# First norm's channel factors: one row, spread by two products with ones instead of a full load

## The chip, the cores and the metric

The kernel runs on one core of a Trainium2 chip. The metric is the device time of one execution in microseconds; the time before is the median of three runs. The profile is of one execution.

## What is computed

A decoder trunk of two layers over 256 tokens of 1024 channels, all in float32. Each layer is

```
h = rmsnorm(x, norm1_gain[l])
x = x + mixer_block(h, ...)      # one projection, three branches, gates, output projection
h = rmsnorm(x, norm2_gain[l])
x = x + moe_ffn(h, ...)          # 16 experts, two of them for each token
```

and the norm, on which the change bears, is

```
y = xf * lax.rsqrt(jnp.mean(xf * xf, axis=-1, keepdims=True) + RMS_EPS)
return (y * gain.astype(jnp.float32)).astype(x.dtype)
```

The gain is one factor for each of the 1024 channels, the same for every token.

## The kernel before

Tokens lie on the 128 partitions in two tiles (t = 0, 1); the channels lie along the free axis. The factors of the first norm therefore have to stand on every partition: the host repeats them 128 times, and the kernel loads a 128 x 1024 tile, gain_b, of 512 KB (line 434 for the first layer, line 482 for the second, which comes much later, behind weights).

Each engine has its own hand-written program, and semaphores tie them together. At the start SP issues, on one queue and in this order: the first constants (identity, rope frequencies, epsilon; 145 columns, NFIRST), tile 0 of x (512 KB), gain_b, tile 1 of x, four quarters of the first unit of mixer weights (line 441), the layer's parameters, the second unit, the rest of the constants, the third unit. ScalarE issues the positions on its own queue (line 1093).

The norm of layer 0 then runs through all engines. ScalarE squares a tile of x and sums it (line 1131) and takes the root (line 1133). VectorE takes the reciprocal (line 1467) and multiplies x by it and by gain_b, half a tile (512 channels) at a time (line 1488, `normed`); before the first of these it waits for gain_b. TensorE transposes each half tile (line 584, `norm1_transposes`). ScalarE copies it as the high part hT_hi (line 1165), and VectorE subtracts to get the low part hT_lo (line 1494): each matrix product of the mixer is made of three products of high and low parts. The weights are split in the same way, a quarter at a time: high part by ScalarE (line 1116), low part by VectorE (lines 1472 and 1482). With these TensorE starts the value projection (line 604, `first_values`).

While it waits for the norm TensorE multiplies the identity by itself, into a corner of M0 that nobody reads (line 565, `keep_busy`). A float32 product is two instructions on TensorE, a transpose one. VectorE meanwhile prepares rope angles from the positions (lines 1428 to 1446). Each engine works its list in the order written, so that VectorE's list is: angles; reciprocal of tile 0; wait for the factors; two multiplications; reciprocal of tile 1; third multiplication; first low part of h; fourth multiplication; first low part of the weights (line 1472); two more low parts of h; and so on to line 604's second quarter of weights.

M0 and M1 are two PSUM tiles of 128 x 1024. M1 is first used in layer 0 by the gates of the recurrent branch (line 722), long after the norm. Line 815 shows an operation like the added one: it spreads values over the partitions by a product with ones.

Of the kernel before, what the change touches and what calls it, by code (L numbers as in the profile page):

```python
# [24 lines left out]
ALU = mybir.AluOpType  # L25
# [3 lines left out]
P = 128  # L29
# [13 lines left out]
ROPE = 16  # L43
# [82 lines left out]
def columns(widths):  # L126
# [7 lines left out]

LOW = 32
CONST, NCONST = columns([
    ("ident", P), ("freq", ROPE), ("eps", 1), ("mean", 1), ("ones", P), ("before", P), ("gla_mask", P),
    ("band", NPAT * T), ("iota", T + CAP), ("caps", NPASS), ("key4", NG), ("key16", NE),
    ("one", 1), ("router_w", DC * LOW), ("router_b", NE), ("earlier", 16), ("fold", NE)])
NFIRST = CONST["eps"][1]  # L140
PAR, NPAR = columns([
    ("gate_b", 2), ("out_gain", 1), ("conv_w", TAPS * WC), ("conv_b", WC), ("b_a", WC),
    ("b_x", WC), ("lam", WC), ("w_a", WC * P), ("w_x", WC * P), ("q_gain", P), ("k_gain", P),
# [3 lines left out]
def build(nc, x, positions, const, par, gain1, gain2, w_mix, w_gate, w_up, w_down, out):  # L147
    with ExitStack() as ctx:
# [15 lines left out]
        def sem(name):  # L164
            return ctx.enter_context(nc.semaphore(name))
# [32 lines left out]
        gain_b = sb("gain_b", [P, D])  # L198
# [16 lines left out]
        M1 = ctx.enter_context(nc.psum_tensor("M1", [P, 1024], F32))  # L215
# [16 lines left out]
        ident, ones = c("ident"), c("ones")  # L232
        eps, one = c("eps"), c("one")
# [64 lines left out]
        consts_in, more_consts_in, pos_in, x_out = sem("consts_in"), sem("more_consts_in"), sem("pos_in"), sem("x_out")  # L298
        x_in = [sem(f"x_in{t}") for t in range(NT)]
        quarter = [sem(f"quarter{n}") for n in range(PIECES)]  # L300
        gain1_in = sem("gain1_in")
        par_in, gain2_in = sem("par_in"), sem("gain2_in")
        setup_step, setup_act, rope_ready = sem("setup_step"), sem("setup_act"), sem("rope_ready")
        pairs_known = sem("pairs_known")
# [15 lines left out]
        xn_ready, rinv_ready = Signal("xn_ready", 2 * NT), Signal("rinv_ready", NT)  # L320
# [107 lines left out]
        def _(sp):  # L428
            x_tiles = x.rearrange("b (t p) d -> p (b t) d", p=P)
            sp.dma_start(cst[:, 0:NFIRST], const[:, 0:NFIRST]).then_inc(consts_in, 16)  # L430
            for t in range(NT):
                sp.dma_start(xs[:, t, :], x_tiles[:, t, :]).then_inc(x_in[t], 16)
                if t == 0:
                    sp.dma_start(gain_b[:, :], gain1[0]).then_inc(gain1_in, 16)

            def mixer_unit(l, k):
                slot = k % MIX_RING
# [14 lines left out]
            start = 0  # L452
            for l in range(DEPTH):
# [72 lines left out]
                start = end  # L526
# [9 lines left out]
            for half in range(2):  # L536
                for t in range(NT):
# [5 lines left out]
                    cols = slice(half * 512, (half + 1) * 512)  # L543
# [8 lines left out]
        def _(pe):  # L552
            mm = nc.tensor.matmul
# [8 lines left out]
            def keep_busy(n):  # L562

                for _ in range(n):
                    mm(M0[:, 768:768 + P], ident, ident, start=True, stop=True)

            start = 0
            for l in range(DEPTH):
# [111 lines left out]
                            between(n)  # L680

                if l == 0:
                    keep_busy(6)
                    pe.wait_ge(x_in[0], 16)
                    keep_busy(2)
                else:
                    keep_busy(6)
                pe.wait_ge(rms_sd.sem, rms_sd.at(l, 1))
# [13 lines left out]
                for cc in range(DC):  # L702
                    for k, part in enumerate((hT_hi, hT_lo)):
                        g = cc % 4 * LOW
                        last = mm(M0[g:g + LOW, 512:512 + T], low[:, cc, :], part[:, cc, :].bitcast(F32),
                                  start=cc < 4 and k == 0, stop=cc >= 4 and k == 1, skip_group_check=True)
# [4 lines left out]
                for g in range(2):  # L711
                    last = mm(M0[:, g * T:(g + 1) * T], prm[:, a + g * P:a + (g + 1) * P],
                              h0(0, T), start=True, stop=True)
# [24 lines left out]
                for g in range(2):  # L738
                    for t in range(NT):
                        for hh in range(2):  # L740
                            cols = slice(g * T + t * P, g * T + (t + 1) * P)
                            last = mm(M1[:, (hh * 4 + g * 2 + t) * P:(hh * 4 + g * 2 + t + 1) * P],
                                      k_inv[hh * DK:(hh + 1) * DK, cols], q_dec[hh * DK:(hh + 1) * DK, cols],
                                      start=True, stop=True)
                last.then_inc(gsc_ps.sem, 1)
                pe.wait_ge(lru_sig.sem, lru_sig.at(l, 2))
                for i in range(4):
                    last = nc.tensor.transpose(M0[:, i * P:(i + 1) * P], k_dec[:, i * P:(i + 1) * P], ident)
# [7 lines left out]
                for n in (0, 2, 1):  # L756
                    b = (n % 2) * CH
                    for g in range(2):
                        col = (512 if n % 2 == 0 else 0) + (n // 2 * 2 + g) * P
                        for hh in range(2):  # L760
                            kd = kdT[b:b + CH, (g * 2 + n // 2) * P + hh * DK:(g * 2 + n // 2) * P + (hh + 1) * DK]
                            vv = va[b:b + CH, (n // 2) * 512 + (2 * g + hh) * DV:(n // 2) * 512 + (2 * g + hh + 1) * DV]
                            last = mm(M0[hh * DK:(hh + 1) * DK, col:col + DV], kd, vv, start=True, stop=True)
# [29 lines left out]
                for b in range(NT * HG):  # L793
                    last = mm(M0[:, b:b + 1], gsq[:, b * P:(b + 1) * P], c("mean"), start=True, stop=True)
# [19 lines left out]
                for i in range(2):  # L814
                    last = mm(M0[:, i * 512:(i + 1) * 512], ones, gsq[:, i * 512:(i + 1) * 512],
                              start=True, stop=True)
# [90 lines left out]
                for cc in range(WC):  # L907
                    parts = parts_of(piece0 + cc, hT_hi, hT_lo)
                    for t in range(NT):
                        if cc == 0:  # L910
                            open_slot(J_OUT + t)
                        last = out_product(t, cc, parts)
# [4 lines left out]
                for t in range(NT):  # L917
                    for cc in range(WC, DC):
                        last = out_product(t, cc, parts_of(piece0 + cc, hT_hi, hT_lo))
# [8 lines left out]
                for t in range(NT):  # L928
                    pe.wait_ge(parts_sb.sem, parts_sb.at(l, t + 1))
                    last = mm(M1[:, 512 + t * NE:512 + (t + 1) * NE], lparts[t], c("fold"), start=True, stop=True)  # L930
# [155 lines left out]
                start = end  # L1086
# [3 lines left out]
        def _(act):  # L1090
            A = nc.scalar.activation

            act.dma_start(pos_i[:, :], positions.rearrange("b (t p) -> p (b t)", p=P),
                          allow_slow_non_contiguous=True).then_inc(pos_in, 16)
            act.wait_ge(consts_in, 16)
            start = 0
            for l in range(DEPTH):
# [208 lines left out]
                for i in range(len(GATE_JOBS)):  # L1306
                    kind, n, half = GATE_JOBS[i]
                    j = J_G + i
                    s = i - 2
                    if 0 <= s < STEPS:  # L1310
                        h, t = s // NT, s % NT
# [18 lines left out]
                    if kind == "g":  # L1330
# [4 lines left out]
                        if n == 1:  # L1335
                            before = J_G + GATE_JOBS.index(("p", 0, half))
# [65 lines left out]
                start = end  # L1402
# [11 lines left out]
        def _(dve):  # L1414
# [33 lines left out]
            start = 0  # L1448
            for l in range(DEPTH):
# [36 lines left out]
                def normed(t, half):  # L1486
                    cols = slice(half * 512, (half + 1) * 512)
                    v.scalar_tensor_tensor(out=xn[:, t, cols], in0=xs[:, t, cols], scalar=rinv[:, t:t + 1],
                                           in1=gain_b[:, cols], op0=ALU.mult, op1=ALU.mult).then_inc(xn_ready.sem, 1)

                def first_hT_low(t, half):
                    dve.wait_ge(hT_hi_ready.sem, hT_hi_ready.at(l, 2 * t + half + 1))
# [3 lines left out]
                                    ALU.subtract).then_inc((hT_lo_half.sem, taken[t].sem)[half], 1)  # L1496

                inverse_rms(0, 0)
                dve.wait_ge(gain1_in, 16 * l + 16)
                normed(0, 0)  # L1500
                normed(0, 1)
                inverse_rms(0, 1)
# [560 lines left out]
```

## Time and profile before

| | us |
|---|---|
| median of three runs | 1106.08 |
| lowest and highest | 1105.96, 1106.47 |
| span of the profiled execution, first to last instruction | 1104.6 |
| TensorE busy | 1083.6 |
| VectorE busy | 570.7 |
| ScalarE busy | 469.6 |

Of the profiled execution the page gives the span alone; the times of the runs also hold what lies around it. A row of a timeline gives the start and the length of an instruction or of a run of equal ones (x16 is sixteen), its engine and line, what it writes from what it reads, and in brackets how long the engine stood before it and what ended that. PE is TensorE's products, PEld its weight loads, DVE is VectorE, ACT is ScalarE, and SPq and ACTq are the issues of transfers.

### The profile page before, as it was taken

To read this page: it belongs to the slowest core of one execution; us is meant where nothing else is said; L and a number is where in the kernel's file an instruction comes from. 1 tells how busy PE (TensorE), PEld (TensorE's weight loads), DVE (VectorE), ACT (ScalarE), POOL (GpSimd) and SP (SyncE) were. 2 spreads that over 40 slices of the span, in tenths; PEclk is the share of its full clock that TensorE was granted. 3 is DMA by queue.
4 is the path that set the end of the run, shared out by engine and by line. 5 is a ranking of instruction groups with operands and counts; after the bars stand their busy time and mean duration, and the time that the engine had idled before them with its cause. 6 is when DMAs were issued, how large, how long until landed. Compare 5 with 4: busy or idle time off the path is not lost.

```text
span 1104.6 us, 14482 instructions
## 1 busy us (share of the span) xinstructions
PE 1083.6 (98%) x5868; PEld 752.5 (68%) x5868; DVE 570.7 (52%) x911; ACT 469.6 (43%) x758; POOL 2.6 (0%) x5
## 2 busy tenths in 40 slices
PE   8999999999999999999999999999999999999997
PEld 6998888888886344434379988888888753444433
DVE  6669774656565123323277687745665542323222
ACT  5677666565543001011166857656655410010101
POOL 0000000000000000000000000000000000000000
PEclk9999999999999999999999999999999999999999
DMA  9545544253786999999964354452349779999996
GB/s 373 231 153 186 196 152 152 85 220 153 314 363 238 427 429 428 428 428 428 421 270 182 128 195 152 166 214 86 145 164 392 306 296 428 428 428 428 426 429 271
DMA packets 24243, 313.15 MB, mean 284 GB/s; under 512 B 3184, under 2 KB 3312, under 8 KB 5744
## 3 DMA queue, kind: packets, MB, share of 16 engines
q1 hardware_dynamic: 23904, 312.22, 69.8%
q8 instruction: 47, 0.77, 0.3%
q14 instruction: 20, 0.16, 0.0%
q10 hardware_dynamic: 272, 0.00, 0.0%
HBM read 311.16 MB, written 1.05 MB: 283 GB/s over the span
## 4 chain that ended last, share of the span: by engine, by line
PE 87%; DMA 6%; DVE 3%; ACT 2%; issue 1%; SPq 0%; DVEq 0%
PE slot L675 35%; PE M L1023 16%; PE slot L1055 9%; PE slot L658 8%; DMA arena<-in_w_up 6%; PE slot L900 3%; PE slot L965 2%; PE slot L604 2%; PE M L858 1%; PE M L836 1%; PE slot L978 1%; PE M L978 1%; PE M L807 1%; PE M L847 1%; PE M L965 1%; PE M L722 1%
## 5 line engine op out<-in xcount | busy, mean ns | idle before, releaser
L1482 DVE TENSOR_TENSOR w_lo<-ring,w_hi 128x1024 fp32r<-128x1024 f32 x198 | 237.9, 1222 | 145.9 <-ACT w_hi L1116 144.3
L1116 ACT ACTIVATE w_hi<-ring 128x1024 fp32r<-128x1024 f32 x200 | 207.5, 1054 | 96.6 <-PE slot L675 68.1
L675 PE MATMUL slot<-w_hi,hT_hi 128*128 128x512 f32 x480 | 192.0, 400 | 0.0
L675 PE MATMUL slot<-w_lo,hT_hi 128*128 128x512 f32 x480 | 187.2, 390 | 0.0
L675 PE MATMUL slot<-w_hi,hT_lo 128*128 128x512 f32 x480 | 187.0, 389 | 0.0
L1917 DVE TENSOR_TENSOR ring_down<-arena,M 128x512 f32<-128x512 f32 x16 | 11.0, 688 | 204.9 <-PE M L1023 204.9
L675 PEld LDWEIGHTS slot<-w_lo,hT_hi 128*128 128x128 f32 x480 | 90.1, 188 | 19.2
L675 PEld LDWEIGHTS slot<-w_hi,hT_hi 128*128 128x128 f32 x480 | 90.2, 188 | 18.6 <-issue 0.8
L675 PEld LDWEIGHTS slot<-w_hi,hT_lo 128*128 128x128 f32 x480 | 90.2, 188 | 18.2 <-issue 0.5
L1023 PE MATMUL M<-arena 128*64 128x512 f32 x384 | 84.7, 594 | 2.5 <-DMA arena<-in_w_up 2.5
L1023 PE MATMUL M<-ring,arena 128*64 128x512 f32 x384 | 86.0, 593 | 0.0
L658 PE MATMUL slot<-hT_hi,w_hi 128*128 128x256 f32 x256 | 73.4, 287 | 0.0
L658 PE MATMUL slot<-hT_hi,w_lo 128*128 128x256 f32 x256 | 72.4, 283 | 0.0
L658 PE MATMUL slot<-hT_lo,w_hi 128*128 128x256 f32 x256 | 72.4, 283 | 0.0
L1382 ACT ACTIVATE arena<-M 128x512 f32<-128x512 f32 x16 | 9.6, 597 | 136.5 <-PE M L1023 136.5
L1394 ACT ACTIVATE ys_hi<-slot,small 128x512 fp32r<-128x512 f32 (+1 forms) x32 | 21.6, 674 | 106.0 <-PE slot L1055 106.0
L1023 PEld LDWEIGHTS M<-arena 128*64 128x64 f32 x384 | 27.0, 137 | 56.2 <-issue 51.4
L1931 DVE SCALAR_TENSOR_TENSOR ys_lo<-slot,small,ys_hi 128x512 fp32r<-128x512 f32 (+1 forms) x32 | 23.3, 734 | 81.2 <-ACT ys_hi L1394 81.2
L1384 ACT ACTIVATE ring_down<-slot 128x512 f32<-128x512 f32 x16 | 9.6, 598 | 129.8 <-PE slot L1042 129.8
L1023 PEld LDWEIGHTS M<-ring,arena 128*64 128x64 f32 x384 | 27.2, 137 | 53.1 <-issue 52.5
L658 PEld LDWEIGHTS slot<-hT_hi,w_hi 128*128 128x128 f32 x256 | 49.1, 192 | 0.9 <-issue 0.8
L658 PEld LDWEIGHTS slot<-hT_lo,w_hi 128*128 128x128 f32 x256 | 49.1, 192 | 0.1
(307 smaller groups left out, 1661.2 us busy)
## 6 DMA issues: line engine op xcount, KB each, us to landing
ring<-in_w_mix SPq DMA_DIRECT2D x48, 2048.0 KB, 7.7
ring<-in_w_up SPq DMA_DIRECT2D x14, 2048.0 KB, 17.2
arena<-in_w_gate SPq DMA_DIRECT2D x12, 2048.0 KB, 19.0
arena<-in_w_up SPq DMA_DIRECT2D x12, 2048.0 KB, 21.4
arena<-in_w_down SPq DMA_DIRECT2D x12, 2048.0 KB, 25.1
ring<-in_w_gate SPq DMA_DIRECT2D x10, 2048.0 KB, 21.6
ring_up<-in_w_down SPq DMA_DIRECT2D x6, 2048.0 KB, 18.7
ring<-in_w_down SPq DMA_DIRECT2D x6, 2048.0 KB, 20.2
```

The source lines that it names most:

```text
L604: last = mm(o[:, t * 512:(t + 1) * 512], h[:, 2 * n + cc, t * P:(t + 1) * P], w[:, n, cc * 512:(cc + 1) * 512], start=n == cc == k == 0, s ...
L658: last = mm(o[:, (n * tiles + m) * T:(n * tiles + m + 1) * T], w[:, cc, m * P:(m + 1) * P], h[:, cc, :], start=cc == k == 0, stop=cc == ro ...
L675: last = mm(o[:, t * 512:(t + 1) * 512], h[:, 2 * n + cc, t * P:(t + 1) * P], w[:, cc * 512:(cc + 1) * 512], start=n == cc == k == 0, stop ...
L900: last = mm(slotp[t][:, half * 512:(half + 1) * 512], h[:, cc, t * P:(t + 1) * P], w[:, half * 512:(half + 1) * 512], start=cc == k == 0, ...
L965: last = mm(o, part[:, t, cc * P:(cc + 1) * P], sel[:, t, :], start=t == k == 0, stop=t == NT - 1 and k == 1)
L978: last = mm(o[:, half * 512:(half + 1) * 512], selT[:, odd, t * P:(t + 1) * P], part[:, half * 512:(half + 1) * 512], start=k == 0, stop=k ...
L1023: last = mm(M0[i * CAP:(i + 1) * CAP, stage * FF:(stage + 1) * FF], xgT[:, cc, at:at + CAP], wv[:, i, cc % 4 * FF:(cc % 4 + 1) * FF], star ...
L1055: last = mm(o[i * CAP:(i + 1) * CAP, :], hTs[:, f * P + i * CAP:f * P + (i + 1) * CAP], wv[:, i, at + a:at + b], start=f == 0, stop=f == F ...
L1116: A(piece_of(w_hi, i), source(i), ACT.Copy).then_inc(hi_ready.sem, 1)
L1394: A(ys_hi[:, a:b], o, ACT.Copy, scale=gslot[:, odd:odd + 1])\
L1482: v.tensor_tensor(piece_of(w_lo, i), source(i), piece_of(w_hi, i), ALU.subtract)\
L1931: v.scalar_tensor_tensor(out=ys_lo[:, a:b], in0=o, scalar=gslot[:, odd:odd + 1], in1=ys_hi[:, a:b], op0=ALU.mult, op1=ALU.subtract)\
```

## The change

The first layer's load of gain_b is replaced by a load of one row of 4 KB into partition 0, issued by ScalarE ahead of the positions. The column order of the constants changes so that a block of 128 columns of ones comes with the first constants (273 columns in place of 145). TensorE does four idle products, waits for the row, and forms two products of ones (1 x 128) with the row (1 x 512 each) into M1; then one idle product in place of two after tile 0 of x has come. VectorE waits for the products and reads the factors from M1 in layer 0. Layer 1 is as before: gain_b is loaded whole.

```diff
-    ("ident", P), ("freq", ROPE), ("eps", 1), ("mean", 1), ("ones", P), ("before", P), ("gla_mask", P),
+    ("ident", P), ("freq", ROPE), ("eps", 1), ("ones", P), ("mean", 1), ("before", P), ("gla_mask", P),
...
-NFIRST = CONST["eps"][1]
+NFIRST = CONST["ones"][1]
...
-        gain1_in = sem("gain1_in")
+        gain1_in, gain_ps = sem("gain1_in"), sem("gain_ps")
...
                 sp.dma_start(xs[:, t, :], x_tiles[:, t, :]).then_inc(x_in[t], 16)
-                if t == 0:
-                    sp.dma_start(gain_b[:, :], gain1[0]).then_inc(gain1_in, 16)
...
                 if l == 0:
-                    keep_busy(6)
+                    keep_busy(4)
+                    pe.wait_ge(gain1_in, 16)
+                    for half in range(2):
+                        cols = slice(half * 512, (half + 1) * 512)
+                        last = mm(M1[:, cols], ones[0:1, :], gain_b[0:1, cols], start=True, stop=True)
+                    last.then_inc(gain_ps, 1)
                     pe.wait_ge(x_in[0], 16)
-                    keep_busy(2)
+                    keep_busy(1)
...
+            act.dma_start(gain_b[0:1, :], gain1[0, 0:1, :]).then_inc(gain1_in, 16)
             act.dma_start(pos_i[:, :], positions.rearrange("b (t p) -> p (b t)", p=P),
...
-                                           in1=gain_b[:, cols], op0=ALU.mult, op1=ALU.mult).then_inc(xn_ready.sem, 1)
+                                           in1=(gain_b if l else M1)[:, cols], op0=ALU.mult, op1=ALU.mult).then_inc(xn_ready.sem, 1)
...
                 inverse_rms(0, 0)
-                dve.wait_ge(gain1_in, 16 * l + 16)
+                if l == 0:
+                    dve.wait_ge(gain_ps, 1)
+                else:
+                    dve.wait_ge(gain1_in, 16 * l + 16)
                 normed(0, 0)
```

## Rows read from the trace of the kernel before

**Rows 1.** The page: the span, and busy time, share and instructions of each engine.
```profile
span 1104.6 us, 14482 instructions
...
PE 1083.6 (98%) x5868; PEld 752.5 (68%) x5868; DVE 570.7 (52%) x911; ACT 469.6 (43%) x758; POOL 2.6 (0%) x5
```

**Rows 2.** The chain of waits, 0 to 60 us: start, length, what.
```profile
2.13 5.85 DMA xs<-in_x
...
15.32 9.82 PE slot L604 x42
25.14 1.90 PE M L705 x32
```

**Rows 3.** ScalarE's timeline in the opening.
```profile
0.74 0.48 ACTq L1093 DMA_DIRECT2D pos_i<-in_positions  x1
...
5.44 1.06 ACT L1131 ACTIVATE arena<-xs 128x1024 f32<-128x1024 f32 x1 [2.24 <-DMA xs<-in_x]
...
6.62 0.29 ACT L1133 ACTIVATE small<-small,cst 128x1 f32<-128x1 f32 x1
8.00 1.06 ACT L1131 ACTIVATE arena<-xs 128x1024 f32<-128x1024 f32 x1 [1.08 <-DMA xs<-in_x]
...
9.38 1.06 ACT L1165 ACTIVATE hT_hi<-slot 128x512 fp32r<-128x512 f32 x2
10.33 1.06 ACT L1116 ACTIVATE w_hi<-ring 128x1024 fp32r<-128x1024 f32 x1
```

**Rows 4.** TensorE's timeline in the opening; the loads of line 565 (ns min/median/max).
```profile
3.02 3.49 PEld L565 LDWEIGHTS M<-cst 128*128 128x128 f32 x16 [3.02 <-DMA cst<-in_const]
...
6.96 1.35 PEld L565 LDWEIGHTS M<-cst 128*128 128x128 f32 x6 [0.46 <-ACT small L1133]
...
8.41 1.11 PE L584 MATMUL slot<-cst,arena 128*128 128x128 f32 x8
...
9.52 0.30 PEld L565 LDWEIGHTS M<-cst 128*128 128x128 f32 x2 [0.24 <-ACT small L1133]
...
L565 PEld LDWEIGHTS M<-cst x28: 186/333/337, 3.0 to 12.5; 128*128 128x128 f32 x28
```

**Rows 5.** VectorE's timeline in the opening.
```profile
3.54 0.17 DVE L1428 CAST small<-pos_i 128x2 f32<-128x2 int32 x1 [2.68 <-DMA pos_i<-in_positions]
...
6.28 0.18 DVE L1446 TENSOR_SCALAR cosb<-cosb 128x32 f32<-128x32 f32 x1
...
7.14 1.41 DVE L1488 SCALAR_TENSOR_TENSOR arena<-xs,small,gain_b 128x512 f32<-128x512 f32 x2
9.51 0.16 DVE L1467 RECIPROCAL small<-small 128x1 f32<-128x1 f32 x1 [0.95 <-ACT small L1133]
9.70 0.75 DVE L1488 SCALAR_TENSOR_TENSOR arena<-xs,small,gain_b 128x512 f32<-128x512 f32 x1
...
11.63 1.22 DVE L1472 TENSOR_TENSOR w_lo<-ring,w_hi 128x1024 fp32r<-128x1024 f32 x1
```

**Rows 6.** DMA issues (KB, us to landing); one stretch (PE, PEld, DVE, ACT, POOL, clock, DMA, GB/s).
```profile
cst<-in_const SPq DMA_DIRECT2D x1, 72.5 KB, 2.2
...
pos_i<-in_positions ACTq DMA_DIRECT2D x1, 1.0 KB, 2.7
...
4.00:5.00 1.00, 1.00 (x7) 1.00 (x6) 0.85 (x5) 0.00 (x0) 0.00 (x0) 1.00 1.02 414
```

**Rows 7.** Line 815 in TensorE's timeline; lines 815 and 742 (ns min/median/max).
```profile
140.25 1.88 PE L815 MATMUL M<-arena,cst 128*128 128x512 f32 x4
...
L815 PE MATMUL M<-arena,cst x8: 590/592/594, 140.2 to 688.0; 128*128 128x512 f32 x8
...
L742 PEld LDWEIGHTS M<-hn x32: 182/188/188, 88.5 to 635.6; 64*128 64x128 f32 x32
```

**Rows 8.** VectorE's same operation with and without a PSUM operand (ns min/median/max).
```profile
L1667 DVE SCALAR_TENSOR_TENSOR arena<-M,prm,arena x4: 741/744/747, 143.6 to 690.7; 128x512 f32<-128x512 f32 x4
...
L1488 DVE SCALAR_TENSOR_TENSOR arena<-xs,small,gain_b x8: 742/748/752, 7.1 to 558.4; 128x512 f32<-128x512 f32 x8
```

## The prediction

> **What bounds the kernel now.** I read the page first. The span is 1104.6 us and TensorE is busy 98% of it [rows 1], so TensorE's stream is the length of the program, and a change in the opening can only move the point from which that stream runs without gaps. The second view is the chain of waits over the first 60 us. It goes through the transfer of the second half of x (2.13 to 7.98), ScalarE's squares of that half, and then VectorE; it reaches TensorE at 15.32 with the value products of line 604 and stays on TensorE from there [rows 2]. The 42 products from 15.32 take 9.82 us, 0.23 us each, and are followed at once by the next line. So the price of every edit below is read at one place: where 15.32 goes. What follows is gated by TensorE's progress and moves with it, the transfers of later weights too.
>
> The timelines of the three engines show what makes 15.32. ScalarE starts its squares (half meaning one tile of 128 tokens, 512 KB) at 5.44 and 8.00, each time released by a transfer of x; these are 2.56 us apart, and between the two halves the queue carries the 512 KB of channel factors (three equal transfers, the last two in 2.56 us: 1.28 us each) [rows 3]. VectorE multiplies the first half by the factors from 7.14, as soon as the root of that half is there; the row names no wait for the factors. It then stands until 9.51 for the root of the second half [rows 5]. TensorE fills its time with idle products and transposes at 8.41 [rows 4].
>
> **The clock in the opening.** The granted-clock column of the stretch view reads 1.00 even at 4 to 5 us [rows 6], but sixteen weight loads of the idle products take 3.49 us, (3.49-0.33)/15 = 0.21 us apart, and the six from 6.96 are (1.35-0.33)/5 = 0.20 apart; the two at 9.52 are 0.30-0.19 = 0.11 apart (a load lasts 333 ns in the middle of all and 186 at the least) [rows 4]. I read the lower level (1.2 GHz) up to about 8.4 and the upper (2.4 GHz) from then on, after some 5.4 us of nearly unbroken idle products.
>
> **The change part by part.**
>
> *Removed: 512 KB in front of the second half of x.* That half and all weights come 1.28 us earlier. *Added: the ones in the first constants.* 72.5 KB becomes 136.5 KB; 64 KB at 414 GB/s is 0.15 us [rows 6], paid by everything behind it: first idle product 3.02 -> 3.17, first half of x 5.44 -> 5.59, second half about 7.98 - 1.28 + 0.15 = 6.85. ScalarE however is busy with the first half until 6.62 + 0.29 + 0.15 = 7.06 [rows 3], so the second square starts at 7.09 instead of 8.00 and its root ends at 8.56 instead of 9.47: 0.9 us gained on that path.
>
> *Added: the row's transfer, ahead of the positions on ScalarE's queue.* One 4 KB row; the two first transfers of their queues landed 2.2 and 2.7 us after their issue [rows 6]. Issued at 0.74 it lands at 2.9 to 3.5, well ahead of about 5.0 when TensorE asks for it: nothing. Were it 2 us late it would cost that much less 1.5. The issue takes 0.48 us [rows 3], so the positions come 0.5 later, and VectorE's angle work (3.54 to 6.46) ends at 6.96 [rows 5]; the first reciprocal is due at 7.1. Hidden, with 0.13 us to spare; without that cover up to 0.4. SP has one issue fewer, which nothing waits for.
>
> *Weights earlier.* ScalarE's and VectorE's later waits for them get shorter, but TensorE has no gap there [rows 2]: nothing.
>
> *Moved and added on TensorE: the two products.* Four idle products instead of six run first: eight instructions at 0.21 from 3.17, so the products start at about 5.0. Their cost has a near twin: line 815 spreads 2 x 512 columns by ones in the same type, four instructions in 1.88 us at the upper clock, (1.88-0.59)/3 = 0.43 apart with 0.59 for each [rows 7]. The lower bound is 1.9 us (clock already up), the upper one twice that, 4 x 0.86 + 0.2 = 3.6 us (clock low throughout). A stationary operand of one row: line 742 loads 64 rows of 128 columns in 188 ns [rows 7], the idle products 128 rows in 186 [rows 4]; I take no discount for one row. I take 3.6, since the products lie from 5.0 to 8.6, nearly all before the rise of rows 4. VectorE then gets the factors at 8.6 instead of 7.3 (7.14 + 0.15): a new wait of 1.3 us, where before it had none.
>
> *Added: the factors read from PSUM.* Line 1667 is the same operation with a PSUM operand: 744 ns, beside 748 ns for line 1488 from SBUF [rows 8]. Nothing (bounds -0.01 to +0.01 each). The Trainium skill ("VectorE: DVE Perf Modes", section on the TRN2 errata) gives 120 fixed cycles for a PSUM source and 58 for an SBUF one; by that the two would add an estimated 0.13 us, and the rows don't bear it out.
>
> *The sum.* VectorE: first multiplications 8.6 to 10.0 (1.41 us, rows 5), reciprocal 10.0, third multiplication at 10.2 instead of 9.70: +0.5. The root at 8.56 is by then long there, so the 0.9 us gained is not used. Next is what VectorE gets from ScalarE. TensorE has eight more idle instructions after the products (0.11 each once the clock is up, 0.21 before), then four transposes for the first half-tile: done at 8.5 + 0.9 + 0.6 = 10.0, the next four at 10.6, as the second multiplication ends at 10.0. ScalarE copies the two at 10.0 to 11.2 and then splits the first weights from 11.2 to 12.25, before 10.33 to 11.39 [rows 3]. VectorE's first residual, 11.63 before, waits for that: 12.3 [rows 5], +0.65. From there the sequence to 15.32 is VectorE's own. So 15.32 goes to 15.9: **+0.5 to +0.65 us**, I take 0.55. If the clock comes up only after the transposes, the eight instructions and eight transposes cost 0.7 more: +1.3.
>
> Of the profiled execution the page gives the span, 1104.6; the median of the runs is 1106.08, 1.5 us more for what lies around the span. 1104.6 + 0.55 = 1105.15, so 1106.6 as a time of runs. The three runs spread over 0.5 us.
>
> **The rivals.**
>
> *The clock is up early, and the load's removal shows.* If it rises by 6.5 the products cost about 2.6 us, end near 7.5, and VectorE hardly waits. Then multiplications at 7.3 to 8.7, root at 8.56, third multiplication at 8.9 instead of 9.70; the transposes and ScalarE's two copies now decide (split of the first weights at 9.7 to 10.05 instead of 10.33), the first residual at 10.9 to 11.1: -0.5 to -0.7, so about 1105.5. For it: TensorE's work is less broken than before (the stand before 6.96 is gone). Against: in the trace it took until 8.4.
>
> *The clock comes up late, and the value products run slowly.* Place: the 42 products from 15.9 on. Each us of them at 1.2 GHz costs half a us. It decides the sign beyond 0.2% when the clock rises after about 18, for then 1.3 us of slower preparation and 0.9 of slow products pass 2.2 us. If the clock needed 5.4 us again from the dense start at 16.6, that is 1.3 + 2.7 = 4.0 us: 1110.1. For it: no row shows how the clock goes with products of one row ahead. Against: TensorE's breaks from 3.2 to 9 are no longer than before.
>
> *Neither matters.* The two effects on 15.32 cancel (products end at 7.8 to 8.0 because the clock rises in their midst): -0.1 to +0.2, 1106.1. It lies between the first rival and the forecast.
>
> *The change does not spread the row in time* (the row's transfer lands behind the first half of x): late by at most 5.6 - 5.0, +0.6 more, 1107.2. Against: it is issued before that half and is 4 KB.
>
> **How the numbers follow.** About 0.2% (2.2 us) is what a measurement of this kernel can tell from no change. Forecast (+0.3 to +1.3) 0.56; early clock (-0.8 to -0.2) 0.15; cancelling 0.15; late row 0.04; late clock 0.10, of which 0.07 beyond 2.2 us. Of the early clock's share 0.02 stands for a gain of over 2.2 us, for which no row leaves room: the opening path gains at most 0.9. So 0.91 within. The range takes in the early clock below (1105.3) and above the slow preparation with the late row, 1106.08 + 1.3 + 0.6 = 1108.0.
>
> **What would show it.** Right: TensorE's two products with four long instructions, some 0.8 us apart, ending near 8.6; VectorE's first multiplication starting there, its wait ended by TensorE; second square at 7.1; line 604 without gaps from about 15.9. Wrong: products ending before 7.5, a start of that line before 15.2, or slow spacing (over 0.4 us) in line 604. If the end moves by more than 15.32 moves, the later stages do not just shift, and the argument fails.

## The result and the profile after

The changed kernel takes 1108.43 us (median of 15 runs, 1107.95 to 1109.42), the kernel before 1106.08 (15 runs, 1105.73 to 1106.67): 2.35 us more, a ratio of 1.0022 with a 95% interval of 1.0015 to 1.0029. The forecast was 1106.6 with a range to 1108.0. The sign was right; the size was not, and the time lies above the range.

The page of the changed kernel, span and busy times, beside [rows 1]:

```profile
span 1106.7 us, 14478 instructions
...
PE 1086.5 (98%) x5866; PEld 753.3 (68%) x5866; DVE 570.4 (52%) x911; ACT 470.0 (42%) x758; POOL 2.6 (0%) x5
```

The chain of waits of the changed kernel, 0 to 60 us (start, length, what), beside [rows 2]; lines 563, 582 and 602 were 565, 584 and 604:

```profile
0.75 2.28 DMA cst<-in_const
...
3.07 2.08 PE M L563 x8
5.15 3.71 PE M L685 x4
8.86 2.01 PE M L563 x8
10.86 1.72 PE slot L582 x8
...
12.60 0.60 ACT hT_hi L1169
13.20 0.95 ACT w_hi L1120
...
14.18 1.23 DVE w_lo L1476
15.40 1.20 DVE hT_lo L1498 x2
16.60 1.14 DVE w_lo L1486
...
17.79 9.81 PE slot L602 x42
```

In [rows 2] the chain reached 15.32 by the transfer of x. Now it is TensorE's own list from the first constants on: idle products, the two products (3.71), the eight idle instructions behind them (2.01) and the transposes (1.72). The gapless run starts 2.47 us later, at 17.79, and then takes what it took (42 products in 9.81). So the read of the profile held in its main point: only the place of 15.32 counts.

TensorE's weight loads in the changed kernel, from 8 us, beside [rows 4]:

```profile
8.78 1.78 PEld L563 LDWEIGHTS M<-cst 128*128 128x128 f32 x8 [1.50 <-issue]
10.44 1.72 PEld L582 LDWEIGHTS slot<-cst,arena 128*128 128x128 f32 x8
...
14.17 0.53 PEld L563 LDWEIGHTS M<-cst 128*128 128x128 f32 x4
```

The same eight transposes in the kernel before:

```profile
8.19 1.09 PEld L584 LDWEIGHTS slot<-cst,arena 128*128 128x128 f32 x8
```

Here is the loss. Eight idle loads in 1.78 us are (1.78-0.33)/7 = 0.21 us apart, and the transposes' eight, 1.72 us in all, are 0.21 apart too (each of these loads lasts 0.23). Before, the transposes' eight took 1.09 us. The lower level of the clock, 1.2 GHz, lasts through both groups here; the four idle loads at 14.17 are 0.11 apart. The trace's record of the granted clock has its first entry, full speed, at 12.71 us here and at 8.56 in the kernel before, and the loads draw together at the same places.

VectorE's timeline in the changed kernel, beside [rows 5]:

```profile
6.32 0.17 DVE L1432 CAST small<-pos_i 128x2 f32<-128x2 int32 x1 [5.46 <-DMA pos_i<-in_positions]
...
9.05 0.18 DVE L1450 TENSOR_SCALAR cosb<-cosb 128x32 f32<-128x32 f32 x1
9.14 0.15 DVE L1471 RECIPROCAL small<-small 128x1 f32<-128x1 f32 x1
9.34 1.40 DVE L1492 SCALAR_TENSOR_TENSOR arena<-xs,small,M 128x512 f32<-128x512 f32 x2
```

The positions came at 6.3 and not at the 4.0 that the prediction had, and the angles ended at 9.23. The first multiplication therefore doesn't even wait for the products (ended 8.86). Its two halves take 1.40 us from PSUM and took 1.41 from SBUF [rows 5].

ScalarE's timeline and the DMA issues of the changed kernel, beside [rows 3] and [rows 6]:

```profile
5.06 1.06 ACT L1135 ACTIVATE arena<-xs 128x1024 f32<-128x1024 f32 x1 [1.80 <-DMA xs<-in_x]
...
7.59 1.06 ACT L1135 ACTIVATE arena<-xs 128x1024 f32<-128x1024 f32 x1 [1.05 <-DMA xs<-in_x]
```

```profile
cst<-in_const SPq DMA_DIRECT2D x1, 136.5 KB, 2.3
...
pos_i<-in_positions ACTq DMA_DIRECT2D x1, 1.0 KB, 4.9
```

### The profile page after: what moved, and what is told of

Same layout as the page of the kernel before. It is cut to its first block, busy times and chain, and to the rows that moved or that the text cites. A ratio compares the mean times of both kernels' runs of the same rounds, so it can differ in the third digit from the quotient of the medians.

```text
span 1106.7 us, 14478 instructions
## 1 busy us (share of the span) xinstructions
PE 1086.5 (98%) x5866; PEld 753.3 (68%) x5866; DVE 570.4 (52%) x911; ACT 470.0 (42%) x758; POOL 2.6 (0%) x5
## 3 DMA queue, kind: packets, MB, share of 16 engines
HBM read 310.64 MB, written 1.05 MB: 282 GB/s over the span
## 4 chain that ended last, share of the span: by engine, by line
PE 88%; DMA 6%; DVE 3%; ACT 2%; issue 1%; DVEq 0%; SPq 0%
PE slot L673 35%; PE M L1026 16%; PE slot L1058 9%; PE slot L656 8%; DMA arena<-in_w_up 6%; PE slot L903 3%; PE slot L968 2%; PE slot L602 2%; PE M L861 1%; PE M L839 1%; PE slot L981 1%; PE M L981 1%; PE M L810 1%; PE M L850 1%; PE M L968 1%; PE M L725 1%
```

## The experiments

Three theories of the late rise: *the rows* (a stretch of one-row products goes with a low clock), *chance* (the rise falls where it falls), *the kind* (four long instructions in place of sixteen short ones). And beside the clock one question: what do the positions cost? Times are medians with the ratio to the kernel before on the same chip, whose medians were 1106.24, 1106.37 and 1106.43 in the three sets; two kernels were profiled a second time, in a single run. "Record" is the first entry of the granted clock at full speed, and "gapless run" the 42 products that the chain reaches last.

**One-row idle products in the kernel before.**

```diff
-                    mm(M0[:, 768:768 + P], ident, ident, start=True, stop=True)
+                    mm(M0[:, 768:768 + P], ident[0:rows, :], ident[0:rows, :], start=True, stop=True)
...
-                    keep_busy(6)
+                    keep_busy(6, 1)
                     pe.wait_ge(x_in[0], 16)
-                    keep_busy(2)
+                    keep_busy(2, 1)
```

> The kernel before, with nothing of the change: only the first eight idle products of layer 0 (sixteen instructions from 3.02 us) take one row of the identity in place of 128, the columns, the count and the full load of the factors as they were. Theory one, the rows: a long stretch of one-row products leaves TensorE at 1.2 GHz. Then the instructions are still about 0.21 us apart at the transposes of 8.4, the upper level comes after 10, line 604 runs without gaps from 16.3 to 17.5 in place of 15.3, and the time is 1107.1 to 1108.3. Theory two, chance: the moment of the rise falls where it falls and follows no rows. Then the rise is between 7 and 10 us, line 604 starts its gapless run at 15.3 and the time stays within 0.4 us of 1106.1.

1106.72 (11 runs), ratio 1.0003 (0.9994 to 1.0012). Its weight loads:

```profile
3.05 3.48 PEld L565 LDWEIGHTS M<-cst 1*128 1x128 f32 x16 [3.05 <-DMA cst<-in_const]
7.02 1.36 PEld L565 LDWEIGHTS M<-cst 128*128 128x128 f32 x6 [0.49 <-ACT small L1133]
8.25 1.72 PEld L584 LDWEIGHTS slot<-cst,arena 128*128 128x128 f32 x8
...
11.83 0.42 PEld L584 LDWEIGHTS slot<-cst,arena 128*128 128x128 f32 x4 [0.51 <-DVE arena L1488]
```

The sixteen one-row loads take the time of the full ones (3.48 and 3.49), and the transposes at 8.25 are slow, as in the changed kernel and unlike [rows 4]; the clock's record begins at 11.25. So the clock part of the row theory holds in this execution with nothing else of the change in the kernel. The price I had put on it was too high: the gapless run starts at 15.60 (+0.28), since here the slow transposes hide in part behind the second half of x, and the time is not clear of the kernel before.

**Full-height products in the changed kernel.** M1 becomes ones, and layer 0 lacks the factors.

```diff
-                        last = mm(M1[:, cols], ones[0:1, :], gain_b[0:1, cols], start=True, stop=True)
+                        last = mm(M1[:, cols], ones, ident.unsqueeze(1).broadcast_to((P, 4, P)), start=True, stop=True)
```

> The changed kernel with the two products at full height: stationary 128 x 128 ones, moving the identity repeated four times (512 columns), so that M1 holds ones; the factors themselves are left out, while the row is still loaded and waited for. Same instructions, same columns, 128 rows in place of 1. Theory one, the rows: the rise comes near 8.5 as before, the eight idle instructions behind the products are 0.11 us apart, line 602 runs without gaps from about 16.0 (0.6 over before, 1.8 under the changed kernel), time 1106.5 to 1106.9. Theory two, chance, and theory three, that four long instructions in place of sixteen short ones hold the clock down: as the changed kernel, rise near 12.7, 17.8, 1108.4.

1107.97 (11 runs), ratio 1.0019 (1.0010 to 1.0028): by the times alone this can't be told from the change, whose ratio was 1.0022. TensorE's timeline:

```profile
3.12 2.07 PE L563 MATMUL M<-cst 128*128 128x128 f32 x8 [3.12 <-DMA cst<-in_const]
4.99 2.98 PE L685 MATMUL M<-cst 128*128 128x512 f32 x4
7.80 1.05 PE L563 MATMUL M<-cst 128*128 128x128 f32 x8
10.29 1.22 PE L582 MATMUL slot<-cst,arena 128*128 128x128 f32 x8 [1.44 <-DVE arena L1492]
```

The same four long instructions, and the clock is up at 7.19: the kind of instruction is out. The eight idle instructions take 1.05 us instead of 2.08. But the gapless run starts at 16.74 and not at 16.0, for TensorE now stands 1.44 us before the transposes. The chain of waits names what:

```profile
1.31 4.94 DMA pos_i<-in_positions
...
9.40 0.76 DVE arena L1492
```

The positions, which I had called hidden. The same kernel, profiled a second time:

> A second look at the kernel with full-height products of the repeated identity and the row's transfer first: spans of its eleven executions went from 1105.2 to 1107.5, those of the same kernel with the positions first from 1104.7 to 1105.3. If the positions' landing makes the spread, this look has its rise before 9 and the angles' end somewhere from 9.2 on, with line 602 following it. If the clock makes it, a span over 1106 comes with a rise after 9.

1107.42, record from 9.00, positions and angles again on the chain (cast at 6.37, first multiplication at 9.39) and the gapless run at 16.73. So the positions fix the start whether the clock rises at 7.2 or at 9.0, and they take back about half of what the earlier clock gives (2.00 us at the start of the run, as the next pair shows).

**The positions first.** In both kernels the two transfers of ScalarE's queue are swapped.

```diff
-            act.dma_start(gain_b[0:1, :], gain1[0, 0:1, :]).then_inc(gain1_in, 16)
             act.dma_start(pos_i[:, :], positions.rearrange("b (t p) -> p (b t)", p=P),
                           allow_slow_non_contiguous=True).then_inc(pos_in, 16)
+            act.dma_start(gain_b[0:1, :], gain1[0, 0:1, :]).then_inc(gain1_in, 16)
```

> The changed kernel with the two transfers of ScalarE's queue swapped: positions first, then the row. In the changed kernel the positions landed 5.0 us after their issue and VectorE's angles ended at 9.2. Theory: the swap brings the positions back to about 3.5 and the angles to about 6.5, VectorE's first multiplication starts at the end of the products (8.9), but TensorE's slow idle products and transposes (8.8 to 12.6) set the end, so the time is that of the changed kernel within 0.4 us: 1108.0 to 1108.8. Rival: the late positions set it, and the swap gives 0.5 us or more: under 1107.9.

> The swap again, on the kernel with full-height products of ones by the repeated identity (factors left out, so layer 0 takes ones). There TensorE's clock rose at 7.2, the products ended near 8.0 and the chain of waits went through the positions (landed 6.3) and the angles (to 9.2). Theory: with the positions first the first multiplication starts at about 8.0 in place of 9.4 and line 602's gapless run at 15.3 to 15.6 in place of 16.7: 1.1 to 1.4 us under the unswapped run. Rival: the positions were on that chain by little, and idle products and transposes take over at once: a gain under 0.5 us.

With the one-row products: 1108.78, ratio 1.0022 (1.0013 to 1.0031), the very ratio of the change. The angles ended at 6.6, VectorE waited for the products, and nothing came of it, as the chain shows:

```profile
5.51 3.71 PE M L685 x4
9.22 2.01 PE M L563 x8
11.22 1.72 PE slot L582 x8
...
18.15 9.82 PE slot L602 x42
```

With the full-height products: 1106.95, ratio 1.0005 (0.9995 to 1.0014), where the same products with the row first had 1.0019. Record from 8.47, gapless run at 16.15. VectorE's line says what is then last:

```profile
8.81 1.41 DVE L1492 SCALAR_TENSOR_TENSOR arena<-xs,small,M 128x512 f32<-128x512 f32 x2 [1.87 <-PE M L685]
```

These two kernels are the cleanest pair: positions first in both, on the same chip, and only the rows of the two products differ (and with them what the products hold). Every run with 128 rows took 1106.64 to 1107.37 us, every one with a single row 1108.42 to 1109.30; the medians are 1.83 us apart and the starts of the gapless run 2.00 (0.14 of this because the constants landed later in the one profiled execution than in the other).

The full-height kernel is also the step of the prediction by itself: products at the low clock, first multiplication at 8.8, +0.83 on the gapless run of this execution where I had summed +0.55. The median of its eleven spans is 0.6 over that of the kernel before on the same chip.

**No idle products behind the two products.**

```diff
                     pe.wait_ge(x_in[0], 16)
-                    keep_busy(1)
...
-                keep_busy(3)
+                keep_busy(3 if l else 0)
```

> The changed kernel without the eight idle instructions (four idle products) between the two products and the transposes of layer 0. If TensorE's own list sets the end, these took 1.8 us of it (8.79 to 10.65); without them the bound becomes VectorE's first multiplications at 9.3 to 10.7, whose angles ended late, so the transposes of the second half tile end at 11.6 in place of 12.6 and line 602 starts its gapless run 0.9 to 1.0 us earlier, at 16.8: 1107.4. Rival: the clock lives on these idle products, rises later still (after 13.5), and what is saved here is lost in slower transposes and in line 602 at 0.43 us a product: 1108.4 or more.

1109.55 (8 runs), ratio 1.0030 (1.0019 to 1.0040): nearer to the rival. The clock's record begins at 14.37 and the transposes are slow again, but the value products are not (0.23 us apart), and the gapless run of the profiled execution starts at 17.61. TensorE's transposes:

```profile
10.45 1.94 PE L582 MATMUL slot<-cst,arena 128*128 128x128 f32 x8 [1.67 <-DVE arena L1491]
```

They start 0.2 us earlier than in the changed kernel (10.65), for TensorE now stands 1.67 us for VectorE, whose angles came late (the chain has `1.31 5.09 DMA pos_i<-in_positions`). The eight instructions took 2 us, and without them the positions take their place on the chain.

**The removal alone.**

```diff
-                if t == 0:
-                    sp.dma_start(gain_b[:, :], gain1[0]).then_inc(gain1_in, 16)
...
+            first(v.memset(gain_b[:, :], 1.0))
```

> The kernel before with the first layer's load of the factors left out and gain_b set to ones by VectorE at the start: the removal alone, with no row, no products and the idle products as they were. (Layer 0's factors are left out.) Theory: the second half of x comes 1.28 us earlier, ScalarE's second square starts at about 6.95 in place of 8.00, and the transposes and ScalarE's copies then decide: line 604's gapless run starts 0.5 to 0.8 us earlier, 1105.3 to 1105.6. Rival: the load was hidden, TensorE's idle products and transposes at 8.2 decide anyway: within 0.2 us of 1106.1.

1105.45 (11 runs), ratio 0.9993 (0.9984 to 1.0002). The second square starts at 7.03 without a wait, the gapless run at 14.70: 0.62 us earlier. That is what the removal gives, and the time is not clear of the kernel before.

**The load behind the second half of x.**

```diff
-                if t == 0:
+                if t == 1:
                     sp.dma_start(gain_b[:, :], gain1[0]).then_inc(gain1_in, 16)
```

> The kernel before with its full load of the factors moved behind the second half of x on the same queue: no row, no products. The second half comes 1.28 us earlier, the factors 1.28 later (about 8.0), so the first multiplication starts at 8.0 in place of 7.1 and the second root is there at 8.5. VectorE's third multiplication starts at 9.6, as before (9.7). Theory: line 604's gapless run within 0.3 us of 15.3, time 1105.8 to 1106.4. Rival: the removal's 0.6 us shows here too because the copies come from the second root: 1105.4 to 1105.6.

1106.52 (11 runs), ratio 1.0000 (0.9991 to 1.0009), gapless run at 15.59: the wait goes from one half of x to the factors.

**Zeros in the rows.** First the row with 127 rows of zeros under it in the products, profiled twice, then in the kernel before idle products that move zeros.

```diff
-                        last = mm(M1[:, cols], ones[0:1, :], gain_b[0:1, cols], start=True, stop=True)
+                        last = mm(M1[:, cols], ones, gain_b[:, cols], start=True, stop=True)
...
-            act.dma_start(gain_b[0:1, :], gain1[0, 0:1, :]).then_inc(gain1_in, 16)
             act.dma_start(pos_i[:, :], positions.rearrange("b (t p) -> p (b t)", p=P),
                           allow_slow_non_contiguous=True).then_inc(pos_in, 16)
+            act.wait_ge(gain_zero, 1)
+            act.dma_start(gain_b[0:1, :], gain1[0, 0:1, :]).then_inc(gain1_in, 16)
...
+            v.memset(gain_b[:, :], 0.0).then_inc(gain_zero, 1)
```

> A version with the factors: VectorE zeroes gain_b at the start, the positions are issued first and the row after the zeroing, and the products take all 128 rows (ones by a tile with the row in partition 0 and zeros elsewhere). Row theory (the products' height sets when the clock rises): rise between 6.5 and 9, products ending near 8.0, line 602 from 15.3 to 15.7, time 1106.0 to 1106.5, as the kernel before. If rows of zeros count as little as missing rows: rise after 11, as the changed kernel, 1108 or more.

> A second look at the kernel whose products take the row and 127 rows of zeros: its profiled execution had a span of 1104.8 us and a rise at 7.2, its other ten spans of 1105.9 to 1106.9. If zeros count as missing rows in most executions, this look has a rise after 10 and slow transposes at a span near 1106.5. If the rise is early here too, the other executions were late for another reason (the row's transfer, which landed 3.9 us after its issue).

```diff
-                    mm(M0[:, 768:768 + P], ident, ident, start=True, stop=True)
+                    mm(M0[:, 768:768 + P], ident, moving, start=True, stop=True)
...
-                    keep_busy(6)
+                    pe.wait_ge(setup_step, 1)
+                    keep_busy(6, merged[:, 0, 0:P])
                     pe.wait_ge(x_in[0], 16)
-                    keep_busy(2)
+                    keep_busy(2, merged[:, 0, 0:P])
...
+            first(v.memset(merged[:, 0, 0:P], 0.0))
```

> The kernel before with one thing changed: the first eight idle products of layer 0 move a tile of 128 x 128 zeros through the identity in place of the identity. 128 rows as before, nothing but zeros in them. If the height of the products as issued is what goes with the rise: rise at 7 to 9, time within 0.3 us of the kernel before. If what the rows hold goes with it: rise after 10.5 as with one-row idle products, line 604 from 15.6, time 0.4 to 0.6 us over.

Zeros moved by the idle products: 1106.43, ratio 0.9999 (0.9990 to 1.0008), record from 8.46, as before. So moving zeros in 128 rows left the rise where it was. The zero rows under the factors: 1108.29 (11 runs), ratio 1.0018 (1.0009 to 1.0028), and the clock rose at 7.20 in the first profiled execution and at 10.15 in the second. The chain of the first, then of the second:

```profile
1.97 3.94 DMA gain_b<-in_gain
5.95 2.58 PE M L685 x4
8.54 0.89 PE M L563 x8
```

```profile
1.97 4.17 DMA gain_b<-in_gain
6.19 3.78 PE M L685 x4
9.97 1.04 PE M L563 x8
```

The row, issued 1.2 us later than in the changed kernel, is first on both chains: the products began at 5.95 and 6.19, after TensorE had stood 0.46 and 0.82 us. Beside the full-height kernel with the positions first (products from 5.16, gapless run at 16.15) the second execution is 1.03 us late with the products and 1.29 with the run, at 17.44: most of this is the late row. The first has nearly the same late row and starts its run at 16.00, for the clock rose amid its products, which took 2.58 us and not 3.78. Ten of the eleven spans are 1105.9 to 1106.9, like the second execution's 1106.6; only the first profiled one is 1104.8. So this kernel loses by the late row together with a clock that in most executions isn't up in time to make up for it. Whether the zeros in the products or the stand ahead of them put the rise off isn't shown: zeros in the idle products did not, but there TensorE had no such stand.

**A version from all this.** The factors come as eight columns of the first constants; GpSimd makes diagonals of them, TensorE spreads them with 128 rows, half by half.

```diff
+            pool.wait_ge(consts_in, 16)
+            for half in range(2):
+                nc.gpsimd.tensor_tensor(
+                    gain_b[:, half * 512:(half + 1) * 512].rearrange("p (c j) -> p c j", c=4),
+                    ident.unsqueeze(1).broadcast_to((P, 4, P)),
+                    c("gain1")[:, 4 * half:4 * half + 4].unsqueeze(2).broadcast_to((P, 4, P)),
+                    ALU.mult).then_inc(gain_diag, 1)
...
+                        mm(M1[:, cols], ones, gain_b[:, cols], start=True, stop=True).then_inc(gain_ps, 1)
```

> A version made from what the runs showed, with the factors and without a transfer of its own for them: eight more columns of the first constants hold the factors by channel, GpSimd multiplies the repeated identity by them (two halves), and TensorE spreads each half by a product of 128 rows of ones, counted half by half; three idle products ahead, none between the products and the root's three; the positions keep the head of ScalarE's queue. Row theory and positions theory together: rise between 7 and 9, products ending near 8, first multiplication at about 7.2, line 604's counterpart without gaps from 14.8 to 15.2, time 0.1 to 0.5 us under the kernel before of the same chip. Rival: GpSimd is slower than 1.1 us a half or the low clock lasts past 9, and it is 0 to 0.8 us over.

1106.05 (11 runs), ratio 0.9996 (0.9987 to 1.0005): 0.0026 of the ratio better than the change, and not clear of the kernel before. The profiled execution is the slowest of the eleven (1107.68, a span of 1104.9 where their median is 1104.1). In it the record begins at 9.13 and the gapless run at 15.64, not between 14.8 and 15.2 as expected. Its chain is TensorE's own list:

```profile
3.37 1.65 PE M L563 x6
5.02 3.41 PE M L685 x4
8.43 1.06 PE M L563 x6
9.50 0.45 PE slot L582 x4
```

The products ran at the low clock and ended at 8.4 instead of about 8. VectorE was late too (shown under the hardware below), but it is not on this chain.

All profiled executions beside each other; run is the start of the 42 products, and the last column is the span less that start.

| kernel | record, us | run, us | span, us | rest, us |
|---|---|---|---|---|
| before | 8.56 | 15.32 | 1104.6 | 1089.2 |
| zeros moved by idle products | 8.46 | 15.04 | 1104.1 | 1089.1 |
| removal alone | 8.08 | 14.70 | 1103.6 | 1088.9 |
| load behind | 8.52 | 15.59 | 1105.2 | 1089.6 |
| full height | 7.19 and 9.00 | 16.74 and 16.73 | 1105.3 and 1105.6 | 1088.5 and 1088.9 |
| full height, positions first | 8.47 | 16.15 | 1105.3 | 1089.1 |
| zero rows | 7.20 and 10.15 | 16.00 and 17.44 | 1104.8 and 1106.6 | 1088.8 and 1089.1 |
| diagonal | 9.13 | 15.64 | 1104.9 | 1089.2 |
| one-row idle products | 11.25 | 15.60 | 1104.7 | 1089.1 |
| **the change** | 12.71 | 17.79 | 1106.7 | 1088.9 |
| positions first | 13.18 | 18.15 | 1106.8 | 1088.6 |
| no idle products behind | 14.37 | 17.61 | 1106.4 | 1088.8 |

In ten profiled executions of kernels with 128 rows in every product the clock rose at 7.2 to 10.2; in four with one-row products at 11.2 to 14.4. Within one kernel it moved by up to 3 us (7.20 and 10.15), and the two groups do not mix. No run separates the rows of the weights from those of the moved operand, nor tries a height between 1 and 128. The last column is the other finding: after the start of the run all kernels are alike within 1.1 us.

One profiled execution can be off its kernel's middle, so the medians of all spans belong beside it. Over the median of the kernel before on the same chip (1104.3 or 1104.4) they are: removal alone -0.7, diagonal -0.3, load behind +0.2, one-row idle products +0.5, full height with positions first +0.6, full height +1.4, zero rows +2.1, positions first with one row +2.6, no idle products behind +2.65. The change's own median span, 1106.7, is 1.0 over that of full height (1105.7).

## Why the prediction was wrong

- **Right: only the start of the gapless run counts.** The rest of the span stays between 1088.5 and 1089.6 in all fourteen profiled executions.
- **Right: the cost of the products.** 5.08 to 8.86 were measured for 5.0 to 8.6, 0.86 apart; no discount for one row. Right too: the read from PSUM (nothing), the row's landing ahead of TensorE's wait in the changed kernel, and the removal's worth, 0.62 us where 0.5 to 0.7 was the first rival's sum.
- **Small misses.** The larger constants cost 0.05 us on the first idle product in place of 0.15 (3.07; the other kernels with them have 2.99 to 3.43). The second square started at 7.59 and not at 7.09, as the second half of x came later than summed; it is not on the chain.
- **Wrong: the clock's rise.** The sum let it come at about 8.5, as in [rows 4], so that the eight idle instructions and the transposes behind the products ran at 2.4 GHz. It came at 12.71. What the prediction had left open in a clause of the late-clock rival, that no row shows the clock with products of one row ahead, was the point that decided.
- **Wrong: the price of a late clock.** The sum has that case, "if the clock comes up only after the transposes", at 0.7 more, +1.3 in all. Measured at the same place, VectorE's first residual (the low part of the first weights): 14.18 in place of 11.63, +2.55, where the forecast had 12.3. Of the 1.9 missing, the idle instructions gave 1.1 (2.01 on the chain for 0.9 in the sum), the eight transposes 0.5 (1.72 for 1.2), and the products ended 0.3 later than 8.6. Sixteen instructions at 0.1 us more are 1.6 and not 0.7; that arithmetic alone would have put the range's end at 1108.9. The late-clock rival itself looked in the wrong place: the value products ran at full speed in every profiled execution.
- **Wrong: the positions are hidden.** Their landing was taken as 2.7 us after the issue, from [rows 6]; issued 0.57 us later it took 4.9. With the clock late this costs the change nothing (the swap alone: same ratio). With it early it costs 0.59 on the start of the run (16.74 to 16.15) and 0.0014 of the ratio between two sets, so one cover hid the other.

The 2.47 us at the start of the run, step by step in single profiled executions: 1.05 go with the one-row products (17.79 to 16.74), 0.59 with the positions (to 16.15), 0.83 with the products where there had been a load (15.32 to 16.15). The order matters: the second shows only when the first is gone. With the positions put first, the rows alone are 2.00 (18.15 to 16.15).

## What to carry to other kernels

Work that is put in place of idle products also takes over their second job: look at how many rows it has, and after moving it check the spacing of weight loads rather than the clock column. A small transfer may land microseconds later when it is issued one place later, beside a large one on another queue (2.7 and 4.9 us here), so "hidden by 0.1 us" is not a cover. Price a slow clock by counting instructions on the path, all of them, up to the last consumer.

## What the runs showed of the hardware

- A one-row product takes its time and leaves the clock low. Sixteen one-row loads took 3.48 us and sixteen full ones 3.49; the record of full speed began at 11.2 to 14.4 us with them and at 7.2 to 10.2 without. With zeros moved in 128 rows of the idle products it began at 8.46.
- A 1 KB transfer on ScalarE's queue landed 2.7 us after its issue at 0.74 and 4.9 after one at 1.31, once x was under way on the other queue; the 4 KB row issued at 1.97 took 4.2. The Trainium skill ("DMA: Bandwidth & Descriptors", section on queues, rings and completion order) says that each DMA engine takes turns between the queues that have work for it, packet by packet; the traces agree in that the 272 packets of the positions ran from 2.1 to 3.1 us in the kernel before and from 3.6 to 5.9 in the changed one, there beside 166 packets of the other queue, and give the price, 2.2 us.
- VectorE beside GpSimd. In the version with the diagonals, VectorE's and then GpSimd's timeline:

```profile
3.62 0.85 DVE L1436 CAST small<-pos_i 128x2 f32<-128x2 int32 x1 [2.75 <-DMA pos_i<-in_positions]
4.50 1.24 DVE L1438 TENSOR_SCALAR sinb<-cst,small 128x16 f32<-128x16 f32 x2
```

```profile
3.40 2.04 POOL L1410 TENSOR_TENSOR gain_b<-cst 128x512 f32<-128x512 f32 x2 [2.95 <-DMA cst<-in_const]
```

The cast takes 0.85 us and the two scalings 1.24 while GpSimd's two multiplications run; they take 0.17 and 0.50 in the changed kernel. The angles ended at 7.95 and the first multiplication began at 8.05 in place of the 7.2 expected. The Trainium skill ("SBUF — State Buffer", section on who interferes with whom) has the two engines share a pair of ports that one holds at a time, casts and scalings among what can take it; the rows agree, with 1.4 us of VectorE's time as the price here; the end of the program did not wait for it in this execution.
